# Prompt compression and gate columns placed between projection matmuls; half of the queries rotated inside prompt attention

## The edit

The 48 gate columns get a buffer of their own, loaded once, and their matmuls alternate with those of the third chunk. The chunks come in the order 0, 2, 3, 4, 1, so that the compressed keys and values are ready early and the second half of the queries comes last. The hidden layer of the compression goes between the matmuls of the last two chunks: two for each matmul of chunk 4 (keys), four for each of the second prompt tile of chunk 1 (values). The second half of the queries is squared, rotated and turned inside prompt attention, during heads 0 to 5. The sigmoid of the gates reads PSUM directly. The scratch rows of the normalization move to the fourth row buffer.

```diff
-        IN_ORDER = ([1, 3, 0, 2, 4, 5], [0, 1, 2, 3, 4, 5])
+        IN_ORDER = ([1, 3, 0, 2, 4, 5], [0, 2, 3, 4, 1])
...
         for i, n in enumerate(IN_ORDER[1]):
-            if i == 5:
+            if i == 0:
+                plan.append((("gw",), None, 0))
+            if i == 4:
                 plan.append((("w1", 0), p_h, 2))
             plan.append((("in", 1, n), in_p[1], 3 * (i + 1)))
         plan.append((("w1", 1), p_h, 4))
...
+            def hidden_prompt(bank, w, k, hf, lo, hi):
+                for o in range(lo, hi):
+                    last = mm(bank[:, 272 + 60 * hf:332 + 60 * hf], w[:, o, hf * P:(hf + 1) * P],
+                              XTp[:, k * 4:k * 4 + 4, o % 8, o // 8:o // 8 + NCP], start=o == 0, stop=o == 15)
+                if hi == 16:
+                    last.then_inc(p_h, 1)
...
                             last = mm(ps[b + t][:, 0:w], xT[:, k, t * P:(t + 1) * P], src[:, k, :], start=k == 0, stop=k == KD - 1)
+                            if l == 1 and i == 2:
+                                mm(ps[b + 2][:, 128 + 48 * t:176 + 48 * t], xT[:, k, t * P:(t + 1) * P], gw[:, k, :],
+                                   start=k == 0, stop=k == KD - 1)
+                            if l == 1 and i == 3:
+                                hidden_prompt(ps[b + 2], w1s, 0, t, 2 * k, 2 * k + 2)
+                            if (l, i, t) == (1, 4, 1):
+                                hidden_prompt(ps[b + 2], w1s, 1, k // 4, 4 * (k % 4), 4 * (k % 4) + 4)
...
             def compress_prompt():
-                for k in range(2):
-                    if k == 0:
-                        pe.wait_ge(t_e[1], 8)
-                    else:
-                        turn_qk(1, (8, 9, 10))
...
-                pe.wait_ge(t_e[1], 11)
+                pe.wait_ge(t_e[1], 8)
                 pe.wait_ge(p_he, 4)
...
@@ prompt1 on TensorE: scores(j), then the end of the loop over pairs @@
+                    if j == 4:
+                        pe.wait_ge(t_e[1], 11)
...
+                    if j == 2:
+                        pe.wait_ge(a_te[1], 6)
+                        turn_qk(1, (8, 9, 10))
...
@@ prompt1 on ScalarE, in the loop over heads @@
                     keep(h)
+                    if h == 0:
+                        roots(1, 4)
+                    if h == 5:
+                        keep_qk(1, (8, 9, 10))
...
@@ project_in on ScalarE, behind each evicted chunk @@
+                    if l == 1 and i >= 3:
+                        silu_prompt(i - 3)
...
@@ prompt1 on VectorE, in the loop over heads @@
                     if h + 1 < NH:
                         first(h + 1)
+                    if h == 0:
+                        head_squares(1, 4)
                     second(h)
+                    if 1 <= h <= 3:
+                        rotate(1, 4, h - 1)
```

More of the change, by code:

```diff
@@ L149, in trunk @@
         tsum = [x.rearrange("p (k n) -> p k n", k=HK) for x in tsum]
+        gw = pq[:, 1600:1600 + KD * 48].rearrange("p (k n) -> p k n", k=KD)
         hidp = pq[:, 2304:2304 + 4 * 60].rearrange("p (j n) -> p j n", j=4)
@@ L228, in trunk @@
         nin = [[min(512, n - c) for c in range(0, n, 512)] for n in (N0, N1)]
-        IN_ORDER = ([1, 3, 0, 2, 4, 5], [0, 1, 2, 3, 4, 5])
+        IN_ORDER = ([1, 3, 0, 2, 4, 5], [0, 2, 3, 4, 1])
         ROPED = ([(1, 512, 8, 0), (3, 1536, 8, 1)],
-                 [(0, 0, 8, 2), (1, 512, 8, 2), (2, NQ1, 4, 3), (3, NQ1 + 2 * KVW, 4, 4), (4, NQ1 + 4 * KVW, 4, 5)])
+                 [(0, 0, 8, 2), (2, NQ1, 4, 3), (3, NQ1 + 2 * KVW, 4, 4), (4, NQ1 + 4 * KVW, 4, 5), (1, 512, 8, 2)])
         TURNED = ([(t, 512) for t in range(3)] + [(t, c) for t in range(3) for c in (0, 1536)] + [(t, 1024) for t in range(3)],
-                  [(t, c) for c in (0, 512) for t in range(3)] + [(0, 1024), (1, 1024)] + [(t, None) for t in range(3)])
+                  [(0, 1024), (1, 1024)] + [(t, 0) for t in range(3)] + [(t, None) for t in range(3)] + [(t, 512) for t in range(3)])
         TURNS = ({(3, 0): (0,), (3, 1): (1,), (3, 2): (2,), (4, 0): (3, 4), (4, 1): (5, 6), (4, 2): (7, 8),
                   (5, 0): (9,), (5, 1): (10,), (5, 2): (11,)},
-                 {(2, 0): (0,), (2, 1): (1,), (2, 2): (2,), (3, 0): (3,), (3, 1): (4,), (3, 2): (5,), (4, 0): (6,), (4, 1): (7,)})
+                 {(2, 1): (0, 1), (2, 2): (2, 3), (3, 0): (4,), (4, 1): (5, 6), (4, 2): (7,)})
         def turn_bank(l, i):
-            return ps[2 + i - 8] if l == 1 and i >= 8 else ps[6 + i % 2]
+            return ps[4 + i - 8] if l == 1 and i >= 8 else ps[6 + i % 2]
         def full_chunks(l, pos):
@@ L396, in _ @@
                 kind = name[0]
+                if kind == "gw":
+                    sp.dma_start(gw, w_in[1][:, :, N1 - 48:N1]).then_inc(s_w1, 16)
+                    continue
                 if kind == "late":
@@ L502, in project_in @@
                     b = (i % 2) * 3
+                    if l == 1 and i == 2:
+                        pe.wait_ge(s_w1, 96)
+                    if l == 1 and i == 3:
+                        pe.wait_ge(t_e[1], 2)
+                        w1s = take(pe, "w1", 0).rearrange("p (i n) -> p i n", i=16)
                     for t in range(2):
+                        if (l, i, t) == (1, 4, 1):
+                            w1s = take(pe, "w1", 1).rearrange("p (i n) -> p i n", i=16)
                         for k in range(KD):
@@ L507, in project_in @@
                             last = mm(ps[b + t][:, 0:w], xT[:, k, t * P:(t + 1) * P], src[:, k, :], start=k == 0, stop=k == KD - 1)
+                            if l == 1 and i == 2:
+                                mm(ps[b + 2][:, 128 + 48 * t:176 + 48 * t], xT[:, k, t * P:(t + 1) * P], gw[:, k, :],
+                                   start=k == 0, stop=k == KD - 1)
+                            if l == 1 and i == 3:
+                                hidden_prompt(ps[b + 2], w1s, 0, t, 2 * k, 2 * k + 2)
+                            if (l, i, t) == (1, 4, 1):
+                                hidden_prompt(ps[b + 2], w1s, 1, k // 4, 4 * (k % 4), 4 * (k % 4) + 4)
                         last.then_inc(in_p[l], 1)
                         turn_qk(l, TURNS[l].get((i, t), ()))
+                    if l == 1 and i == 2:
+                        for k in range(KD):
+                            mm(ps[b + 2][0:TS, 224:272], xT[:, k, TP:T], gw[:, k, :], start=k == 0, stop=k == KD - 1)
                     if w == 512:
@@ L514, in project_in @@
                                           start=k == 0, stop=k == KD - 1)
-                    else:
-                        for k in range(KD):
-                            last = mm(ps[b + 2][0:TS, 0:w], xT[:, k, TP:T], src[:, k, :], start=k == 0, stop=k == KD - 1)
                     last.then_inc(in_p[l], 1)
@@ L525, in turn_qk @@
                     t, c = TURNED[l][i]
-                    if l == 1 and i >= 8:
-                        pe.wait_ge(q_d[1], 13 + t)
-                    elif l == 0 and c in (0, 1024):
+                    if l == 1:
+                        pe.wait_ge(q_d[1], {1024: 4, 0: 1, None: 10, 512: 13}[c] + t)
+                    elif c in (0, 1024):
                         if t < 2:
@@ L533, in turn_qk @@
                     else:
-                        pe.wait_ge(q_d[l], {512: 3, 1024: 6, 1536: 3, 0: 0}[c] * (l == 1 or c == 1536) + t + 1)
+                        pe.wait_ge(q_d[0], {512: 1, 1536: 4}[c] + t)
                     if 2 <= i < 8 or (l == 0 and i >= 8):
@@ L849, in turn_w @@
                         pe.wait_ge(a_te[1], h)
+                    if h == 6:
+                        pe.wait_ge(t_e[1], 11)
                     W = R[:, h % 3, :]
@@ L966, in _ @@
             project_in(0)
-            pe.wait_ge(in_e[0], 3 * len(nin[0]))
+            pe.wait_ge(in_e[0], 3 * len(IN_ORDER[0]))
             pe.wait_ge(in_q[0], full_chunks(0, 5))
@@ L987, in _ @@
             project_in(1)
-            pe.wait_ge(in_e[1], 3 * len(nin[1]))
+            pe.wait_ge(in_e[1], 3 * len(IN_ORDER[1]))
             compress_prompt()
@@ L1049, in squares, with roots, silu_prompt @@
                     f(sqT[:, k, :], hT[:, k, :], ACT.Square).then_inc(n_sq[i], 1)
-            def project_in(l):
[L1052 to L1060, removed]
+            def roots(l, pos):
+                h0 = 0
+                for gi, (n, _, H, _) in enumerate(ROPED[l]):
+                    if IN_ORDER[l].index(n) == pos:
+                        act.wait_ge(q_rc[l], gi + 1)
+                        f(ss[:, 0:2, h0:h0 + H], ss[:, 0:2, h0:h0 + H], ACT.Sqrt)
+                        f(ss[0:TS, 2, h0:h0 + H], ss[0:TS, 2, h0:h0 + H], ACT.Sqrt).then_inc(q_rs[l], 1)
+                    h0 += H
+            def silu_prompt(k):
+                for j in range(2 * k, 2 * k + 2):
+                    act.wait_ge(p_h, j + 1)
+                    f(hidp[:, j, :], ps[(5, 2)[k]][:, 272 + 60 * (j % 2):332 + 60 * (j % 2)], ACT.Silu,
+                      bias=cb[:, j:j + 1]).then_inc(p_he, 1)
```

(71 more changed lines are left out.)

## What the kernel has to compute

```python
def compress_blocks(x, pe, w1, w2):                      # blocks of 32 rows, stride 16: 15 blocks here
    ...
    flat = jnp.moveaxis(blocks, 3, 2).reshape(B, n_cmp, H, CMP_BLOCK * D)
    return jax.nn.silu(flat @ w1) @ w2

def odd_layer_mixer(x, ...):
    proj = xn @ w_in                                     # 1024 queries, 6 x 256 keys and values, 48 gates
    q = rope(rms_norm(proj[..., :n_q].reshape(B, T, NSA_HQ, HEAD_DIM), g_q), pos)
    kvs = proj[..., n_q:n_q + n_kv].reshape(B, T, 6, NSA_HKV, HEAD_DIM)
    gates = jax.nn.sigmoid(proj[..., n_q + n_kv:])
    k_cmp, k_slc, k_win = (rope(rms_norm(kvs[:, :, i], g_k[j]), pos) for j, i in enumerate((0, 2, 4)))
    ...
# attention: o = g0 * o_compressed + g1 * o_selected + g2 * o_window, for each of 16 query heads
```

## The kernel as it stood

| | before |
|---|---|
| time, median of 3 runs | 1502.7 us (1501.96 to 1507.53) |
| profiled execution: its own time, its span | 1509.88 us, 1508.1 us |
| PE busy | 1384.9 us, 92% of the span |
| DVE, ACT, POOL busy | 686.7, 334.1, 214.9 us |
| mean granted clock of TensorE | 0.929 |
| chain that ended last, by engine | PE 84%, DVE 6%, DMA 3%, ACT 3% |

### One profiled run, no edit

The page is one execution under the profiler, slowest core; times in us unless marked ns, Lnnn a source line. Parts: engine busy times, 40 slices in busy tenths (PEclk is TensorE's granted clock), DMA queues, the critical chain, the costliest instruction groups (busy, mean ns, idle before and its releaser), DMA issues.

```text
span 1508.1 us, 25794 instructions
## 1 busy us (share of the span) xinstructions
PE 1384.9 (92%) x10168; PEld 1103.0 (73%) x10168; DVE 686.7 (46%) x1511; ACT 334.1 (22%) x863; POOL 214.9 (14%) x293
## 2 busy tenths in 40 slices
PE   7996898879899999999999999987778979999996
PEld 4453676548687888889999974685545558999996
DVE  1706545432122221056777438617723315777742
ACT  2114434322222221110000001326724311000000
POOL 1102095000000000011111111060012211111100
PEclk9996898969999999999999999956889979999998
DMA  7338796785355551044543634250036663454340
GB/s 273 127 112 316 239 345 231 251 289 180 112 168 168 168 168 57 0 129 151 168 151 116 209 113 150 79 164 11 1 109 195 200 210 125 155 168 151 116 154 32
DMA packets 145642, 236.08 MB, mean 157 GB/s; under 512 B 9554, under 2 KB 101970, under 8 KB 145106
## 3 DMA queue, kind: packets, MB, share of 16 engines
q1 hardware_dynamic: 140386, 212.39, 42.8%
q0 software_dynamic: 5136, 22.05, 4.3%
HBM read 229.09 MB, written 13.64 MB: 161 GB/s over the span
## 4 chain that ended last, share of the span: by engine, by line
PE 84%; DVE 6%; DMA 3%; ACT 3%; SPq 2%; issue 2%; POOL 0%; DVEq 0%; ACTq 0%; POOLq 0%
PE ps L706 18%; PE ps L790 15%; PE ps L507 10%; PE ps L731 10%; PE ps L471 10%; PE ps L674 4%; PE ps L684 2%; PE ps L611 2%; PE ps L811 2%; PE ps L656 2%; PE ps L918 2%; PE ps L513 1%; DMA ring<-in_cache_kv 1%; DMA ring<-in_state_win 1%; SPq L360 1%
## 5 line engine op out<-in xcount | busy, mean ns | idle before, releaser
L790 PE MATMUL ps<-big,proj 128*128 128x252 f32 x1024 | 227.9, 379 | 0.0
L790 PEld LDWEIGHTS ps<-big,proj 128*128 128x128 f32 x1024 | 192.4, 191 | 27.2 <-issue 5.0
L1038 ACT ACTIVATE big<-ps 64x256 f32<-64x256 f32 (+3 forms) x300 | 136.0, 467 | 206.0 <-PE ps L471 204.6
L471 PE MATMUL ps<-ct,ring 128*128 128x128 f32 x960 | 145.1, 298 | 22.6 <-DMA ring<-in_cache_kv 10.7
L507 PE MATMUL ps<-ring,xT 128*128 128x512 f32 (+1 forms) x384 | 160.6, 574 | 2.0 <-DMA ring<-in_w_in 2.0
L471 PEld LDWEIGHTS ps<-ct,ring 128*128 128x128 f32 x960 | 113.7, 151 | 65.4 <-issue 37.4
L507 PEld LDWEIGHTS ps<-ring,xT 128*128 128x128 f32 x384 | 69.9, 192 | 80.3 <-issue 77.5
L1656 DVE COPY big<-ps 64x256 f32<-64x256 f32 x128 | 54.0, 422 | 159.9 <-PE ps L471 158.6
L706 PE MATMUL ps<-kT,proj 128*128 128x144 f32 x960 | 124.1, 286 | 0.0
L706 PEld LDWEIGHTS ps<-kT,proj 128*128 128x128 f32 x960 | 120.3, 190 | 0.0
L1842 POOL TENSOR_TENSOR big<-rows 128x576 f32<-128x576 f32 x22 | 51.0, 2319 | 261.4 <-DVE rows L1565 228.1
(11 more groups left out here) (283 smaller groups left out, 2020.5 us busy)
## 6 DMA issues: line engine op xcount, KB each, us to landing
ring<-in_cache_kv SPq DMA_DIRECT2D x128, 512.0 KB, 5.7
ring<-in_w_gu SPq DMA_DIRECT2D x44, 1024.0 KB, 7.7
ring<-in_w_in SPq DMA_DIRECT2D x11, 2048.0 KB, 8.0
ring<-in_w_down SPq DMA_DIRECT2D x16, 1408.0 KB, 6.5
ring<-in_cache_kv SPq DMA_DIRECT2D x64, 256.0 KB, 3.0
ring<-in_w_out SPq DMA_DIRECT2D x4, 2048.0 KB, 8.1
ring<-in_cache_kv SPq DMA_DIRECT2D x64, 128.0 KB, 3.2
ring<-in_state_win SPq DMA_DIRECT2D x16, 512.0 KB, 5.5
```

Of the source, the lines that this page charges most:

```text
L471: return nc.tensor.transpose(out, in_, C("ident", 0, rows, rows))
L790: last = mm(ps[j % 2][:, 0:NKV * NCS], w1r(j // 2, o)[:, (j % 2) * P:(j % 2 + 1) * P], KC[:, b % 2, (j // 2) * 4:(j // 2) * 4 + 4, o % 8, ...
L1038: return f(out, in_, ACT.Copy)
```

## On the chip

The kernel needs nearly the same time, 0.42% more.

The changed kernel took 1513.8 us (median of 13 runs, 1509.17 to 1525.19), the kernel before 1507.62 us beside it (13 runs, 1501.96 to 1515.96). The ratio is 1.0042, 95% interval 1.0023 to 1.0062: slower by about 6 us. The profiled execution took 1513.8 us with a span of 1512.1 us, against 1509.88 and 1508.1 before.

A forecast was written before the change was run, and what follows sets the result against it. TensorE was taken to set the pace up to prompt attention, VectorE and TensorE taking turns inside it. The sum was 1502.7 - 11 - 2.5 + 14 = about 1503 us, range 1490 to 1516.

The forecast's parts named there:

- the clock: At the start of prompt attention: starting at the full clock may give 2 or 3 us more, 2.5 in the sum.
- the turning: Inside prompt attention: turning the queries before the fifth pair of heads adds 3 us of ping-pong between TensorE and ScalarE.
- The compression passes cost half between projection matmuls: In the last two chunks: the clock holds between 512-column matmuls, so 128 compression passes cost 13.9 us, not 27.8.
- Interleaving hides little else: In the last two chunks: weight loads of the compression stay exposed, so alternating with projection matmuls hides little beyond the clock gain.
- The stall for the second weight: In the projection: the second compression weight comes only after the chunk before it is freed, a stall of 1.5 us.
- The tail behind the last chunk: Before attention: ScalarE's 5.13 us of key copies ahead of the last SiLU, with the output matmuls about 9 us.
- the gate columns with their sample rows: In the projection: the gate columns keep about 4 us, plus one for the sample rows, 5 in the sum.
- The whole gain: From the gate columns to the first attention scores: 29 us stand in place of 39.8, 11 us gained.
- the forecast's own terms: Up to the first scores: compression passes 13.9, gate columns 5, weight stall 1.5 and tail 9 us replace 39.8.
- VectorE's new work costs 11 us net of what hides in its waits: Inside prompt attention: squaring and rotating half the queries takes about 15 us; some 4 hide in VectorE's waits, 11 do not.
- The strongest counter-case: In the last two chunks: clock falls to 0.50, kernel ends at about 1517 us; slower by over 0.5% had chance 0.26.

## Review

### Why the prediction was right

The forecast was that the kernel stays within half a per cent (1503 us on a base of 1502.7), because a gain ahead of prompt attention and a loss inside it cancel. Measured: 1513.8 us beside 1507.62, a ratio of 1.0042 (1.0023 to 1.0062). The base had moved by 5 us between the first three runs and all 13; against its own base the change costs 6 us where the forecast had none. So the mechanism, a gain and a loss of the same size, is right, but the balance was not as even as forecast: two terms of the sum, the clock and the turning, erred to the same side by 2.5 and about 2 us, and the rest by about 1.5 us to the other.

The main cause of the outcome is the work that was moved into prompt attention. The second half of the queries was squared and rotated by VectorE, and turned by TensorE, under projection matmuls before; inside attention, where VectorE and TensorE take turns, it made that stretch 14.9 us longer (90.9 to 105.7 us) and ate the 11.5 us that the compression gave. There TensorE waited 9.0 us more for VectorE and 2.6 us more for ScalarE, and had 3.2 us more to do. With the deferral alone in the old kernel, attention grew by 16.2 us and the kernel took 1520.94 us, ratio 1.0105. With all of the change but the deferral (the last two chunks then hold keys and values), attention was back at 90.6 us and the kernel took 1501.86 us, ratio 0.9960.

- **The compression passes cost half between projection matmuls: right.** The 128 passes went from 217 to 110 ns each, 27.8 to 14.1 us (13.9 forecast). The reason given, the clock of 1.00 in place of 0.50, holds: with the deferral alone the old compression began before the clock had fallen, and its first 14 passes took about 107 ns each. The Trainium skill, "TensorE: Matmul & The Clock Gate", section "LDWEIGHTS (loading the stationary operand)", gives a weight load of P columns P/1.2 ns, from which I estimate 107 ns for 128 columns; the 107 to 111 ns a pass at 1.00 agree, the 217 ns at 0.50 are not in its formula.
- **Interleaving hides little else: right.** With the same passes in blocks behind the wide ones the stretch took 111.3 us, against 111.4 us alternating.
- **The stall for the second weight: right**, 1.64 us against 1.5. The tail behind the last chunk was 8.3 us (992.9 to 1001.2) against 9, the gate columns with their sample rows about 4.1 us against 5. The whole gain was 11.5 us against 11; the forecast's own terms (13.9, 5, 1.5 and 9 in place of 39.8) give 10.4, rounded up.
- **Attention starting at the full clock gives 2 or 3 us: wrong.** This is the step that failed. The tail lets TensorE stand idle for 4.40 us, the clock fell to 0.50 at about 996 us, and the first scores at 1001.23 us cost 0.80 us for four passes, exactly as before. The 2.5 us of the sum came to nothing.
- **VectorE's new work costs 11 us net of what hides in its waits: nearly right.** It was 14.5 us of work, and without it and ScalarE's two small roots attention was 9.9 us shorter, so 4.6 us hid (4 forecast); VectorE's waits for TensorE were 4.7 us longer without it.
- **The late turning adds 3 us of ping-pong between TensorE and ScalarE: too small.** With the vector work left out, 4.9 us stayed, of which 3.3 us are TensorE's own longer work and 1.6 us its waits. The rows show it waiting 2.18 us for ScalarE, turning for 2.5 us, and waiting again for 0.46 us.

In sum the forecast was -11 - 2.5 + 14 = +0.5; the traces give -11.5 + 14.9 = +3.4 us, the timed medians 6.2 us. The strongest counter-case, that short passes among wide ones pull the clock down, did not occur: the clock was 1.00 to the end of the last chunk, at 993 us.

### What to carry to other kernels

Short passes that are bound by weight loads cost 107 to 113 ns here wherever the clock was at 1.00 and 217 ns at 0.50, and directly behind wide passes they met it at 1.00; alternating them was not needed. Before taking work out from under a stage that TensorE limits, look at who limits the stage it goes to. The same 14.5 us of VectorE were free in the projection, which became only 1.2 us shorter without them and without the query turns, and cost 9.9 us in a stage where the two engines wait for each other. Split a change that has a gain and a loss: here the first half, the interleaving alone, was 6 us faster than the kernel before (ratio 0.9960).

### What the runs showed of the hardware

The clock does not fall at the same point of the same work. In the kernel before it fell inside the gate columns, with TensorE busy all the time:

```profile
972.50:974.00 1.50, 1.50 (x16) 1.50 (x15) 1.00 (x3) 0.00 (x0) 0.29 (x1) 1.00 0.87 273
974.00:975.50 1.50, 1.50 (x15) 1.41 (x15) 1.40 (x4) 0.00 (x0) 0.00 (x0) 0.62 1.06 367
```

In the kernel with the deferral alone the same gate columns ran at 1.00 to their end, and the fall came 1.7 us into the compression:

```profile
969.02:973.60 4.58, 4.57 (x52) 4.38 (x48) 2.44 (x6) 0.37 (x1) 1.15 (x4) 1.00 0.71 229
```

With the compression passes in blocks behind wide ones, 64 passes of 60 columns in a row kept 1.00. What tells these apart no run here shows.

A change of ScalarE's table and back, for two small roots inside attention of the changed kernel, took from 1018.51 to 1021.43 us, 2.9 us, two loads of 1.28 us among it:

```profile
1017.38 1.11 ACT L1062 ACTIVATE big<-ps 128x384 f32<-128x384 f32 x3 [5.16 <-PE ps L477]
1018.51 1.28 ACT L1081 ACT_TABLE_LOAD   x1
...
1020.14 1.28 ACT L1253 ACT_TABLE_LOAD   x1
1021.43 0.40 ACT L1253 ACTIVATE rows<-rows,st 128x128 f32<-128x128 f32 x1
```

The Trainium skill, "ScalarE: Activation LUTs", section "What ACT_TABLE_LOAD costs", gives 1.28 us for the load, which agrees, and 1.38 us more for a drain, which these rows do not show.
